# Two gate blocks of the modulation moved out of the attention, and the order of work inside its head groups

### What is the reference?

```python
def adaln(cond, w, b):
    mod = cond @ w + b
    shift, scale, gate = jnp.split(mod, 3, axis=-1)
    return shift[:, None, :], scale[:, None, :], gate[:, None, :]
...
def windowed_attention(h, w_qkv, sink, w_out, cos, sin):      # mixer of the second layer
    ...
    m = jnp.maximum(jnp.max(s, axis=-1, keepdims=True), sink_l)
    e = jnp.exp(s - m)
    p = e / (jnp.sum(e, axis=-1, keepdims=True) + jnp.exp(sink_l - m))
    o = jnp.einsum("bnkgqj,bnjkd->bnqkgd", p.astype(h.dtype), vb).reshape(B, S, qd)
    return o @ w_out
...
def trunk_layer(...):                                          # third layer, "block two" in the kernel
    mod_l = jnp.split(jax.nn.silu(c) @ lp['ada_w'] + lp['ada_b'], 6, axis=-1)
    sh1_l, sc1_l, g1_l, sh2_l, sc2_l, g2_l = [m[:, None, :] for m in mod_l]
    hl = rmsnorm(xl, lp['norm1_g']) * (1.0 + sc1_l) + sh1_l
    ...
    xl = xl + g1_l * (jnp.concatenate([a_l, b_l, p_l, h_l], axis=-1) @ lp['w_out'])
    hl2 = rmsnorm(xl, lp['norm2_g']) * (1.0 + sc2_l) + sh2_l
    y = moe(hl2.reshape(B * S, D), router_w, router_b, lp['moe_w1'], lp['moe_w3'], lp['moe_w2'])
    xl = xl + g2_l * y
```

### What was edited?

The order in which the weight pieces are loaded and the modulation blocks are made changes: 14 comes behind the input weights of block two, 17 behind its output weights. Gate blocks are no longer turned into columns. In the attention, pieces of block 13 and units of the output projection stand between the transposes and the multiply with the values.

```diff
-P_ATT_OUT = P_ADA_2 + 28
+P_ATT_OUT = P_ADA_2 + 20
...
-P_OUT2 = P_IN2 + 10
-P_MOE_C = P_OUT2 + 4
+P_ADA_14 = P_IN2 + 10
+P_OUT2 = P_ADA_14 + 4
+P_ADA_17 = P_OUT2 + 4
+P_MOE_C = P_ADA_17 + 4
...
+ORDER = (*range(14), 15, 16, 14, 17)
+COLUMNED = tuple(g for g in ORDER if g % 3 != 2)
...
-        ADA_IN_GROUP = {0: (12, range(4)), 1: (13, range(4)), 2: (14, range(2)), 3: (14, range(2, 4)),
-                        4: (15, range(2)), 5: (15, range(2, 4))}
-        COLUMNS_IN_GROUP = {1: 12, 2: 13, 4: 14, 6: 15}
+        ADA_13_IN_GROUP = {3: range(1), 4: range(1, 3), 5: range(3, 4)}
...
-            as_columns(8)
             ada_block(9)
...
             as_columns(9)
-            for T in range(NT):
-                ada_block(10 + T)
+            ada_block(10)
+
+            def turned_queries(T):
                 pe.wait_ge(S("q_rotated"), T + 1)
...
-                as_columns(10 + T)
-            pe.wait_ge(S("kT_ready"), NT)
-            pe.wait_ge(S("qT_ready"), NT)
...
+            def beside_probs(g):
+
+                if g == 2:
+                    as_columns(12)
+                if g in ADA_13_IN_GROUP:
+                    if g == 3:
+                        pe.wait_ge(S("mod_copied"), copied(12))
+                    for kp in ADA_13_IN_GROUP[g]:
+                        ada_piece(13, kp)
+                if g > NKV:
+                    if g == NKV + 1:
+                        pe.wait_ge(S("oT_ready"), NKV)
+                    last = out_unit(0, g - NKV - 1)
+                    if g == NG:
+                        last.then_inc(S("out_ps"), 1)
+
+            turned_queries(0)
+            as_columns(10)
             scores(0)
+            turned_queries(1)
             for g in range(NG + 1):
                 if g + 1 < NG:
                     scores(g + 1)
-                if g in COLUMNS_IN_GROUP:
-                    as_columns(COLUMNS_IN_GROUP[g])
+                if g == 0:
+                    ada_block(11)
+                    pe.wait_ge(S("mod_copied"), copied(9))
+                    ada_block(12)
+                    pe.wait_ge(S("row_copied"), read(11))
+                    pe.wait_ge(S("mod_copied"), copied(10))
...
                     last.then_inc(S("pT_ps"), 1)
+                    beside_probs(g)
                     pe.wait_ge(S("pT_ready"), g1 + 1)
...
-                if g in ADA_IN_GROUP:
-                    b, pieces = ADA_IN_GROUP[g]
-                    if pieces.start == 0:
-                        pe.wait_ge(S("mod_copied"), copied(b - 1))
-                    for kp in pieces:
-                        ada_piece(b, kp)
-                if g >= 6:
-                    pe.wait_ge(S("oT_ready"), NKV)
-                    out_unit(0, g - 6)
-            out_unit(0, 3).then_inc(S("out_ps"), 1)
+                if g == 6:
+                    as_columns(13)
...
+                    if g == 9:
+                        ada_block(14)
...
-            gate_row(5, 1, 0)
+            for kp in (0, 1):
+                ada_piece(17, kp)
             pe.wait_ge(S("mask_ready"), 4)
             mm(ps[:, 4, E:2 * E], earlier, mask[:, 1], False, True)
             mm(ps[:, 4, 2 * E:3 * E], ones, mask[:, 1], False, True).then_inc(S("rank_ps"), 1)
+            for kp in (2, 3):
+                ada_piece(17, kp)
             pe.wait_ge(S("xn_act"), 7)
             pe.wait_ge(S("onehot3_ready"), 1)
             first_gather(pe, mm, 0, 4)
+            pe.wait_ge(S("row_copied"), read(17))
+            gate_row(5, 1, 0)
...
-            for g in range(10, 16):
+            for g in range(10, 14):
                 ada_pieces(g)
...
-            for g in range(16, CBS):
+            for g in (15, 16):
                 ada_pieces(g)
...
                 if g % 3 == 2:
-                    act_(gate_rows[:, g // 3, :], ps[:, bank, :], ACT.Copy)
-                act_(mod_row[:, g % 2, :].rearrange("p (f q) -> p f q", f=4),
+                    act_(gate_rows[:, g // 3, :], ps[:, bank, :], ACT.Copy).then_inc(S("row_copied"), 1)
+                    return
```

More of the change, by code:

```diff
@@ L330, in ada_at @@
         def ada_at(g):
-            for first, n in ((16, P_TAIL_B), (9, P_ADA_2), (8, P_ADA_8), (7, P_ADA_7), (6, P_ADA_6), (3, P_FC_FOURIER + 2),
+            for first, n in ((17, P_ADA_17), (15, P_TAIL_B), (14, P_ADA_14), (9, P_ADA_2), (8, P_ADA_8), (7, P_ADA_7), (6, P_ADA_6), (3, P_FC_FOURIER + 2),
                              (2, P_ADA_1), (1, P_ADA + 5), (0, P_ADA)):
@@ L340, in ada_bank @@
                 return (0, 4, 6)[g]
-            return g % 2 if g < 6 else 5 if g == 6 else 7 if g in (9, 11) or 11 < g < 16 else 6 + g % 2
+            return g % 2 if g < 6 else {6: 5, 8: 6, 10: 6, 11: 5, 14: 5, 15: 6, 16: 7, 17: 6}.get(g, 7)
         def columns_at(g):
@@ L348, in columns_at, with read, turned @@
                 return 4, 24 * (g - 2)
-            return 2 + g % 2 if g < 8 or g >= 16 else ada_bank(g), 0
+            return 2 + g % 2 if g < 8 or g >= 15 else ada_bank(g), 0
+        def read(g):
+            return ORDER.index(g) + 1
+        def turned(g):
+            return COLUMNED.index(g)
         def copied(g):
-            return 2 + g - 5
+            return turned(g) - 1
         def rows_of(w):
@@ L590, in scores @@
                 _, T, kv = groups[g]
-                if g >= 2:
+                if g == 0:
+                    pe.wait_ge(S("kT_ready"), NT)
+                if g < 2:
+                    pe.wait_ge(S("qT_ready"), g + 1)
+                else:
                     pe.wait_ge(S("masked"), g - 1 if g <= NKV else g)
@@ L634, in pe_attention @@
                     last.then_inc(S("oT_ps"), 1)
-                if g in ADA_IN_GROUP:
-                    b, pieces = ADA_IN_GROUP[g]
-                    if pieces.start == 0:
-                        pe.wait_ge(S("mod_copied"), copied(b - 1))
-                    for kp in pieces:
-                        ada_piece(b, kp)
-                if g >= 6:
-                    pe.wait_ge(S("oT_ready"), NKV)
-                    out_unit(0, g - 6)
-            out_unit(0, 3).then_inc(S("out_ps"), 1)
+                if g == 6:
+                    as_columns(13)
             pe.wait_ge(S("oT_ready"), NG)
-            pe.wait_ge(S("mod_copied"), copied(15))
+            pe.wait_ge(S("mod_copied"), copied(13))
             gate_row(2, 0)
@@ L660, in act_attention @@
                     .then_inc(S("kT_ready"), 1)
+            ada_rows(10)
             for T in range(NT):
-                ada_rows(10 + T)
                 sc_.wait_ge(S("qT_ps"), T + 1)
@@ L674, in act_attention @@
                     act_(st[:, 8:12], st[:, 8:12], ACT.Exp).then_inc(S("exps_ready"), 1)
+                if g < 2:
+                    ada_rows(11 + g)
                 if g:
@@ L685, in act_attention @@
                         .then_inc(S("oT_ready"), 1)
-                if g in ADA_IN_GROUP and ADA_IN_GROUP[g][1].stop == 4:
-                    ada_rows(ADA_IN_GROUP[g][0])
+                if g == 5:
+                    ada_rows(13)
         TWO_PI_HI = 6.28125
@@ L725, in dve_attention @@
             dve.wait_ge(S("piece_used"), P_QKV + 6)
-            columns_out(8)
             for T in range(NT):
@@ L741, in dve_attention @@
                 then(dve, v.tensor_tensor(qr[:, T], qr[:, T], rtmp, ALU.add), "q_rotated")
-                columns_out(9 + T)
-            columns_out(11)
+            for b in (9, 10):
+                columns_out(b)
             groups = head_groups()
@@ L764, in dve_attention @@
                          "negmax_ready")
+                if g in (3, 7):
+                    columns_out(12 if g == 3 else 13)
                 if g:
@@ L773, in dve_attention @@
                          "probs_ready")
[L774 to L778, removed]
+            dve.wait_ge(S("mod_copied"), copied(13))
+            bias_and_gains(9, 15, [(3, (3, 0)), (4, (4, 1)), (6, (4, 2))])
             gate_sum(2)
@@ L916, in dve_context, with sync_block2 @@
                                           mod[:, 3 * SITE5, j % 4, j // 4, 2:3], ALU.mult, ALU.add), "hcT_ready")
-        def sync_block2(sp, stream, wide_pieces, half_pieces):
+        def sync_block2(sp, stream, wide_pieces, half_pieces, ada_pieces):
             wide_pieces(P_IN2, A["w_in_2"][0])
@@ L921, in sync_block2 @@
             half_pieces(P_IN2 + 8, A["w_in_2"][0], 2 * D)
+            ada_pieces(14)
             v = rows_of(A["w_out_2"][0])
@@ L924, in sync_block2 @@
                 stream(P_OUT2 + i, v[:, 2 * q:2 * q + 2, 0:D])
+            ada_pieces(17)
             def expert_pieces(n0, e):
@@ L989, in pT2_count, with pe_block2 @@
             return g + 1 if g < 8 else 8 + 2 * (g - 7)
-        def pe_block2(pe, mm, tr, transposed_norm, h_ready, gate_row):
+        def pe_block2(pe, mm, tr, transposed_norm, h_ready, gate_row, ada_piece, ada_block):
             def wide_in(q):
@@ L1225, in pe_block2 @@
                     last.then_inc(S("oaT_ps"), 1)
-                    pe.wait_ge(S("y_spec"), 2)
```

(63 more changed lines are left out.)

### What did one profiled run look like?

One profiled execution on the slowest core, in us unless ns is written; L12 is line 12 of the kernel. 1 busy time (PEld: TensorE's weight loads), 2 busy tenths in 40 slices (PEclk: granted clock), 3 DMA queues, 4 the chain that ended last, 5 costly groups with the idle time before them and its releaser, 6 DMA issues.

```text
span 1770.3 us, 25786 instructions
## 1 busy us (share of the span) xinstructions
PE 1369.3 (77%) x11312; PEld 744.1 (42%) x11312; DVE 440.5 (25%) x1018; ACT 226.6 (13%) x476; POOL 25.8 (1%) x46
## 2 busy tenths in 40 slices
PE   7999665666666589897666667666699978999997
PEld 4655332333323244444333323322346645655553
DVE  1664210013100023643000101000026464322122
ACT  2122000010000021521000000000022323100001
POOL 1000000000000000000000000000020000000000
PEclk9998888888978899998788888877899998999999
DMA  9999999999999997959999999999961303899996
GB/s 376 360 363 358 428 422 426 423 426 423 427 422 427 423 406 293 406 210 398 423 427 423 427 423 427 423 425 424 420 224 59 143 12 107 318 421 421 421 421 257
DMA packets 89485, 640.13 MB, mean 362 GB/s; under 512 B 8508, under 2 KB 8508, under 8 KB 43296
## 3 DMA queue, kind: packets, MB, share of 16 engines
q1 hardware_dynamic: 85712, 625.85, 86.0%
q0 software_dynamic: 3664, 12.64, 2.1%
HBM read 637.40 MB, written 1.96 MB: 361 GB/s over the span
## 4 chain that ended last, share of the span: by engine, by line
DMA 47%; PE 45%; DVE 4%; ACT 2%; issue 1%; SPq 0%; DVEq 0%; ACTq 0%
PE ps L2106 43%; DMA ring<-in_moe_w_up 31%; DMA ring<-in_moe_w_down 12%; PE ps L2109 2%; DMA ring<-in_ada_w 2%; DMA ring<-in_fc_w_in 2%; ACT work L2477 1%; DMA ring<-in_moe_w 1%; ACT hT L2477 0%; SPq L317 0%; DVE work L2875 0%; DVE work L2886 0%; DVE work L2894 0%; DVE xn L1852 0%; DVE work L1672 0%
## 5 line engine op out<-in xcount | busy, mean ns | idle before, releaser
L2106 PE MATMUL ps<-ring,work 128*32 128x256 f32 (+3 forms) x7696 | 761.9, 462 | 327.3 <-DMA ring<-in_moe_w_gate 142.8
L2106 PEld LDWEIGHTS ps<-ring,work 128*32 128x32 f32 (+2 forms) x7696 | 351.6, 132 | 715.2 <-issue 271.9
L2477 ACT ACTIVATE work<-ps 128x256 f32<-128x256 f32 (+3 forms) x171 | 79.2, 468 | 1206.3 <-PE ps L2106 1011.1
L2909 DVE TENSOR_TENSOR work<-work,ps 128x256 f32<-128x256 f32 x32 | 13.5, 421 | 617.6 <-ACT work L2477 617.6
L2106 PE MATMUL ps<-work 32*128 32x256 f32 (+7 forms) x1098 | 151.2, 443 | 16.1 <-ACT work L2477 12.9
L2106 PEld LDWEIGHTS ps<-work 32*128 32x128 f32 (+4 forms) x1098 | 87.6, 195 | 75.9 <-issue 54.1
L2106 PE MATMUL ps<-ring,hT 128*128 128x512 f32 (+1 forms) x224 | 90.6, 564 | 3.5 <-ACT hT L2477 2.4
L2106 PE MATMUL ps<-ring,condT 128*32 128x512 f32 x560 | 74.2, 647 | 3.2 <-DMA ring<-in_ada_w 3.2
L2106 PE MATMUL ps<-work,xn 128*128 128x128 f32 (+2 forms) x448 | 68.8, 307 | 3.7 <-DVE work L1862 3.5
L2109 PE MATMUL ps<-const,work 128*128 128x128 f32 (+1 forms) x392 | 62.9, 289 | 10.6 <-ACT work L2477 7.8
L2106 PE MATMUL ps<-hT,ring 128*128 128x256 f32 x288 | 65.6, 388 | 4.7 <-DMA ring<-in_fc_w_in 3.0
(11 more groups left out here) (304 smaller groups left out, 678.3 us busy)
## 6 DMA issues: line engine op xcount, KB each, us to landing
ring<-in_moe_w_up SPq DMA_DIRECT2D x64, 2048.0 KB, 18.2
ring<-in_moe_w_down SPq DMA_DIRECT2D x128, 1024.0 KB, 16.0
ring<-in_moe_w_gate SPq DMA_DIRECT2D x63, 2048.0 KB, 16.8
ring<-in_moe_w SPq DMA_DIRECT2D x102, 1024.0 KB, 10.5
ring<-in_ada_w SPq DMA_DIRECT2D x70, 1024.0 KB, 13.9
ring<-in_w_in SPq DMA_DIRECT2D x10, 1024.0 KB, 17.3
ring<-in_fc_w_in SPq DMA_DIRECT2D x6, 1024.0 KB, 16.2
ring<-in_attn_w_qkv SPq DMA_DIRECT2D x6, 1024.0 KB, 20.3
```

The lines of the kernel that those rows point to most:

```text
L2106: return pe.matmul(out, lhsT, rhs, start=start, stop=stop, skip_group_check=True)
L2477: return nc.scalar.activation(out, in_, f, **kw)
L2909: v.tensor_tensor(hid, act, ps[:, 5, 0:SEQ], ALU.mult).then_inc(S("hid_ready"), 1)
```

### How long did it take before?

| what | us or share |
|---|---|
| median time | 1773.39 |
| profiled execution, span | 1770.3 |
| TensorE busy | 1369.3 (77%) |
| VectorE busy | 440.5 (25%) |
| ScalarE busy | 226.6 (13%) |
| chain that ended last | DMA 47%, TensorE 45%, VectorE 4%, ScalarE 2% |
| queue of the weights | 625.85 MB, 86.0% of 16 engines' span |

### Did it help?

Change in run time: -0.64%.

The changed kernel took 1760.57 us (median of 8 runs, 1756.30 to 1764.29) against 1770.54 us before (8 runs, 1766.88 to 1773.79). The ratio is 0.9936 with a 95% interval of 0.992 to 0.9953: 0.64% faster, which is 11.3 us of the time before; the two medians lie 10.0 us apart.

A forecast was written before the change was run, and what follows sets the result against it. The prediction took TensorE's chain and handoffs to bound the attention, and transfers waiting for the ring to bound the expert stage. 1773.4 less 13 (attention) plus 2 (block two) gave 1762 us, range 1754 to 1770.

The forecast's parts named there:

- The total, 1762 us: Whole kernel: 1773.4 less 13 in the attention plus 2 in block two gives 1762 us, range 1754 to 1770.
- the attention's saving moves everything behind it: Expert stage: its transfers start again only when the attention's output multiplies free the ring, so any attention saving is passed on.
- The attention was to save 13 us: Attention: filled waits, two blocks fewer and dropped column products, less a loss to VectorE and ScalarE, save about 13 us.
- Filling the copy waits: Head groups: modulation pieces and output units fill most waits for ScalarE's copy, about 1.1 us each, saving about 6 us.
- the removal of two blocks from the groups: Head groups: blocks 14 and 15 leave, each about 4.2 us of a 4.41 us row, saving 8.4 us.
- The loss to VectorE in the light groups: Light head groups: VectorE and ScalarE become the limit, which gives back about 2 to 3 us.
- The dropped column products: Attention: column products that are no longer made save 1 us.
- Block two was to cost 2 us: Block two's routing: the gate row moves behind the first gather, delaying the last expert stage by 2 us.
- Block 14: Block two: its products go into a TensorE idle time of 5.66 us and are free.
- The gate row: Routing in block two: 3.43 us long, moves behind the first gather where only 1.60 us were idle, plus 2 us.

### Why was the prediction right, and which steps were not?

The main cause of the gain is the placing of work between the transposes of the probabilities and their product with the values, so that TensorE no longer stands still while ScalarE copies the probabilities. With the changed kernel's work put behind the product again, and nothing else undone, the kernel took 0.9995 of the time before (interval 0.9975 to 1.0014), where the change takes 0.9936. Put alone into the kernel before, the same placing brought the kernel to 0.996 (0.9934 to 0.9987). With the blocks moved and the old order of work in the attention, it took 0.9986 (0.9966 to 1.0006), which is not told from 1.

In what follows the attention is the stretch from the end of the query-key-value products to the last output unit; its front ends at the first transposes of probabilities, and the rest are the head groups. The placing alone shortened the groups from 77.7 to 70.4 us, at granted clocks of 0.97 and 0.98. In the changed kernel they took 70.3 us at 0.95, and with the work put back 77.7 us at 0.92; of these 7.4 us, 4.7 are waits and 2.7 the lower clock.

- **The total, 1762 us against 1760.57 measured, was right, and so was the way in which the attention's saving moves everything behind it.** The transfers of the expert stage start again when the last output units free the ring; that moment came about 10 us earlier, and the following stages with it. (The forecast took 11.4 us off a median of 1773.39 us; over eight runs the kernel before took 1770.54.)
- **The attention was to save 13 us; it saved 10.3** (105.0 to 94.7 us). Its terms were off on both sides.
- **Filling the copy waits was put at 6 us, before a loss.** The copy waits were 8.9 us in eight waits. With the placing alone none was left, TensorE waited 2.3 us more for VectorE's scaling of the probabilities, and the attention was 7.2 us shorter.
- **The step that failed is the price of the removal of two blocks from the groups: their full TensorE time, 8.4 us.** With nearly all products of these two blocks left out of the kernel before, TensorE was busy for 5.7 us less in the attention (93.7 to 88.1) and the attention was 2.6 us shorter at the same granted clock of 0.97; 3.1 us returned as waits for VectorE's scaling (1.0 to 4.1 us). With the blocks moved away and the order of the attention left alone, the groups took 74.5 us, 3.2 less than before, at 0.95. Filling and removal together were forecast at 12 us in the groups and gave 7.4, hardly more than the 7.3 of the placing alone; how much of the removal the lower clock hides in the changed kernel's profile stays open, as the same attention took 92.0 us at 0.98 in another.
- **The loss to VectorE in the light groups was seen, but put at 2 to 3 us.** The waits for its scaling rose from 1.0 to 6.1 us: to 3.3 by the placing alone, and by another 2.8 when the blocks left too. The chain of a group through VectorE, from transposes over mask, maximum and scaling to the next transposes, took 5.97 us in the changed kernel. All groups of the kernel before but the first took 6.2 to 7.7 us with the copy wait of 1.11 us in them, and with the placing alone 5.5 to 6.4 us: filling brought them down to about that chain, and removing work below it mostly made TensorE wait. The floor is no property of the arithmetic alone: the mask of a group had to wait until the transposes two groups back had left one of two score buffers. With a third buffer the distance of transposes fell to 4.8 to 4.9 us and the kernel to 0.9899 (0.9867 to 0.993).
- **The dropped column products were put at 1 us; the front alone gave more.** It went from 27.3 to 24.4 us. The products that turn the gate blocks 8 and 11 into columns are gone from it, and those of block 12 stand in the second group. With the old order of the front and the blocks moved it took 25.2 us, so the new order is not what gave most of it.
- **Block two was to cost 2 us; that is not shown.** Block 14, with its 3.64 us, went into an idle time of TensorE of 5.66 us and was free, as forecast. In routing, from the last logits to the first expert product, 19.9 and 21.0 us were taken with the old order in two profiles, and 18.0 to 20.1 in four with the new one. The gate row was priced at 3.43 us, its time at a low clock (0.62); behind the gather it took 1.88 us and ended as the first expert product could begin. Over mixer and routing together the profiles scatter from 203.6 to 211.6 us with the new order and stood at 208.0 and 210.9 with the old, so a loss or gain of 2 us stays open.

So the forecast of the right size was in part luck. Two errors offset each other: about 3 us too much for the attention, and about 2 us of loss that no run shows.

The Trainium skill, in "Perfetto Trace Analysis", section "Identifying the Most-Contended Engine", names the engine with the highest occupancy as the one to improve first, and judges TensorE's own headroom by other measures than the busy time of its matmuls. The runs agree with both: TensorE was the busiest engine (93.7 of 105.0 us) and filling its waits paid 7.2 us, while taking 5.7 us of its busy time away gave 2.6.

### What carries over to other kernels?

Price removed work by what the loop then waits for, not by its length: follow the loop's second longest chain first, and see how far below the present period it lies. Where an engine hands a tile to another and takes it back, put independent work between the two; where the period then equals a chain through two buffers, a third buffer is the next thing to try (here the period went from 6.0 to 4.8 us). And do not split a gain by the difference in busy and idle time of two traces: here TensorE's busy time in the attention fell by 8.8 us and its idle time by 1.5, which looks as if removal had done it; yet with the blocks moved and the work not placed between, the kernel's time is not told from the time before (0.9986, 0.9966 to 1.0006).

### What did the runs show of the hardware?

The same gather of 32 small matmuls in routing took 3.81 us in three profiles, at a granted clock of 1.00 (2.4 GHz), and 5.59 to 6.57 us in five others, at 0.56 to 0.66. The same four matmuls of a gate row took 1.88 us behind the gather and 3.29 to 3.76 us ahead of it. In the profiles with the short gather TensorE had multiplied modulation pieces in the pauses ahead of it; one kernel did so and still had the long one (5.86 us).

The Trainium skill, in "TensorE: Matmul & The Clock Gate", section "What's actually happening", says that the clock is gated by how busy the engine was lately, and that the number of slow matmuls at the start of one and the same kernel varies from run to run. The windows in routing agree with the first: the clock was 0.50 up to the gather where TensorE had been busy for 1.40 us of 5, and 1.00 where it had been busy for 5.00 of 5. They fit the second, though not at the start of a kernel: the same routing code had the short gather in three kernels and the long one in a fourth.
